# The conditioning's last six chunks on GpSimd, and two norms worked by halves of 128 tokens

**Profiler page.** One profiled execution on the slowest core, in us unless ns is written; L12 is line 12 of the kernel. 1 busy time (PEld: TensorE's weight loads), 2 busy tenths in 40 slices (PEclk: granted clock), 3 DMA queues, 4 the chain that ended last, 5 costly groups with the idle time before them and its releaser, 6 DMA issues.

```text
span 1170.9 us, 19162 instructions
## 1 busy us (share of the span) xinstructions
PE 951.2 (81%) x8405; PEld 725.5 (62%) x8405; DVE 504.5 (43%) x958; ACT 351.1 (30%) x688; POOL 47.8 (4%) x65
## 2 busy tenths in 40 slices
PE   2998999898999999699999887876665766565766
PEld 1776778557999987598898885443332433342433
DVE  2344578215888853666765653212111211111213
ACT  2231145304776743545554322100000100000101
POOL 3003411000000000000000010000000000000000
PEclk9999999898999999799999998978787978887979
DMA  9424463455546445544434388999999999999994
GB/s 294 135 93 144 170 239 137 177 193 179 190 159 215 159 168 214 216 144 145 144 145 144 142 311 323 427 428 427 427 428 427 428 428 426 427 428 427 427 429 199
DMA packets 80777, 314.99 MB, mean 269 GB/s; under 512 B 3247, under 2 KB 26960, under 8 KB 64176
## 3 DMA queue, kind: packets, MB, share of 16 engines
q1 hardware_dynamic: 78752, 309.01, 67.1%
q0 software_dynamic: 1344, 2.98, 1.2%
q10 hardware_dynamic: 592, 1.71, 0.4%
HBM read 312.63 MB, written 1.06 MB: 268 GB/s over the span
## 4 chain that ended last, share of the span: by engine, by line
PE 61%; DMA 25%; DVE 6%; ACT 4%; issue 2%; POOL 1%; ACTq 1%; SPq 1%; POOLq 0%; DVEq 0%
PE ps L435 60%; DMA w<-in_w_up 23%; DVE sp L1704 1%; DMA w<-in_w_in 1%; DMA w<-in_w_ada 1%; ACTq L2598 1%; DMA rows<-in_mem_k_norm 1%; SPq L2586 1%; PE ps L2357 0%; PE ps L1918 0%; ACT hts L2438 0%; DVE ht L1726 0%; ACT sp L1695 0%; PE ps L884 0%; ACT pr L971 0%
## 5 line engine op out<-in xcount | busy, mean ns | idle before, releaser
L435 PE MATMUL ps<-w,xg 128*32 128x256 f32 x2048 | 155.7, 471 | 115.5 <-DMA w<-in_w_up 109.5
L435 PE MATMUL ps<-hb,sp 128*128 128x256 f32 x1824 | 231.2, 288 | 6.6 <-DVE hb L1732 6.6
L435 PEld LDWEIGHTS ps<-hb,sp 128*128 128x128 f32 x1824 | 223.8, 192 | 13.6 <-DVE hb L1732 7.8
L435 PEld LDWEIGHTS ps<-w,xg 128*32 128x32 f32 x2048 | 86.8, 135 | 184.3 <-issue 163.0
L1704 DVE TENSOR_TENSOR sp<-w,sp 128x1024 fp32r<-128x1024 f32 (+1 forms) x124 | 145.2, 1203 | 63.4 <-ACT sp L1695 63.2
L1695 ACT ACTIVATE sp<-w 128x1024 fp32r<-128x1024 f32 (+1 forms) x124 | 122.2, 1037 | 54.2 <-PE ps L435 54.1
L2422 ACT ACTIVATE sgl<-ps 64x256 f32<-64x256 f32 x32 | 12.1, 378 | 337.4 <-PE ps L435 337.4
L2482 DVE TENSOR_TENSOR hh<-ps,sgl 64x256 f32<-64x256 f32 x32 | 13.6, 426 | 227.4 <-ACT sgl L2422 227.4
L2501 DVE TENSOR_TENSOR ost<-ps,g2b 32x256 f32<-32x256 f32 x128 | 53.8, 420 | 111.4 <-PE ps L435 108.4
L435 PE MATMUL ps<-w,hts 128*32 128x256 f32 x1024 | 68.0, 410 | 13.0 <-ACT hts L2438 11.4
L435 PE MATMUL ps<-ht,w 128*128 128x256 f32 (+1 forms) x288 | 69.1, 402 | 4.5 <-DMA w<-in_w_in 4.5
(11 more groups left out here) (363 smaller groups left out, 1106.5 us busy)
## 6 DMA issues: line engine op xcount, KB each, us to landing
w<-in_w_down SPq DMA_DIRECT2D x37, 2048.0 KB, 22.0
w<-in_w_gate SPq DMA_DIRECT2D x32, 2048.0 KB, 27.9
w<-in_w_up SPq DMA_DIRECT2D x32, 2048.0 KB, 32.5
w<-in_w_in SPq DMA_DIRECT2D x14, 2048.0 KB, 8.4
w<-in_w_ada SPq DMA_DIRECT2D x12, 2048.0 KB, 8.9
w<-in_w_up SPq DMA_DIRECT2D x22, 1024.0 KB, 6.5
w<-in_w_out SPq DMA_DIRECT2D x4, 2048.0 KB, 8.6
w<-in_w_mem_kv SPq DMA_DIRECT2D x1, 2048.0 KB, 9.2
```

The source lines that it names most:

```text
L435: return q.eng.matmul(o, l, r, start=start, stop=stop, skip_group_check=True)
```

**Timings so far.**

| what | before |
|---|---|
| median of the runs | 1169.91 us |
| the profiled execution: its time, its span | 1173.53 us, 1170.9 us |
| busy: PE, DVE, ACT, POOL | 951.2, 504.5, 351.1, 47.8 us |
| HBM read | 312.63 MB |
| from 226 to 258 us (output projection): PE busy | 31.55 of 32 us |
| from 468 to 486 us (norm 3): PE busy, DVE busy, ACT busy | 8.47, 11.83, 11.12 of 18 us |
| from 486 to 634 us (second block's projection): PE busy, DVE busy | 147.69, 96.98 of 148 us |
| GpSimd, one product of 128x512 (L776), one addition (L779) | 1031 ns, 1258 ns |

**Task.**

```python
# block 1 (256 tokens)
x = x + concatenate([out_a, out_b, out_m]) @ w_out
x = x + conv_ffn(rms_norm(x, ffn_norm_g), w_up, conv_w, conv_b, w_down)   # up 1024 -> 5632, down 2816 -> 1024
# block 2
mod = silu(c) @ w_ada + b_ada                        # 1024 -> 6144: 12 chunks of 512 columns
sh1, sc1, g1, sh2, sc2, g2 = split(mod, 6)
h = rmsnorm(x, norm1_g) * (1 + sc1) + sh1
q_m, k_m, v_m, q_d, k_d, v_d, gate_m, gate_d = split(h @ w_in)            # 1024 -> 5120
...                                                  # two attentions, merge with the gates
x = x + g1 * (merged @ w_out)
h2 = rmsnorm(x, norm2_g) * (1 + sc2) + sh2
x = x + g2 * hierarchical_moe(h2, ...)               # router, 32 experts
out = rmsnorm(x, final_g)
```

**Patch.** Chunks 6 to 11 of the conditioning go to GpSimd, which loads them itself in pieces of two or three rows of blocks into ring slot 1 and multiplies and adds them while the feed-forward runs. Up to the last weight chunk of the second block the ring has two slots (0 and 2). TensorE adds up the partitions of these six chunks near the end of the second block's projection. Norm 2's first half is transposed between the two chunks of the output projection's second half. Norm 3's first half is transposed before the last products of the down projection, its second half after three pieces of the next projection, whose first chunk is now the values (column order 2, 0, 1, 3, ...), which needs only 128 tokens at a time. The attention units start at pieces 28 to 69 instead of 20 to 65.

```diff
+        for i in range(6, 12):
+            name = ("ada", i)
+            chunks[name] = Chunk(name, [ada_rows(i, a, b) for a, b in ADA_ROWS[i]], 1, held[1], (s["ada_w"], 48 * (i - 5) + 16 * (i == 11)))
+            held[1] = name
+        ORD2 = (2, 0, 1, 3, 4, 5, 6, 7, 8, 9)
...
-            place(name, (2 + i) % 3, *parts)
+            place(name, 1 if name == ("out2", 1) else 2 - 2 * (i % 2), *parts)
...
+        FB = [(0, 1, 2, 3), (4, 5, 6, 7), (0, 1, 2, 3), (0, 1, 4, 5), (0, 1, 2, 3)]
...
-                    b = 4 * (n % 2) + 2 * h + k // 4
+                    b = FB[n][2 * h + k // 4]
...
+        def ada_late_gp(q, i):
+            e, ch = q.eng, chunks["ada", i]
+            o, done = lacc_of(i), 15 * (i - 5)
+            for z, ((a, b), (dst, src)) in enumerate(zip(ADA_ROWS[i], ch.parts)):
+                n, w = b - a, dst(ch.ap)
+                q.wait_ge(*(used(ch.before) if i == 6 and z == 0 else (s["ada_k"], done)))
+                e.dma_start(w, src).then_inc(ch.tok[0], 16)
+                q.wait_ge(ch.tok[0], ch.tok[1] - 16 * (len(ch.parts) - 1 - z))
+                for k in range(n):
+                    e.tensor_tensor(w[:, k, :], w[:, k, :], bc(cpv[:, a + k, 0:1], [128, 512]), MUL).then_inc(s["ada_k"], 1)
+                q.wait_ge(s["ada_k"], done + n)
+                if z:
+                    e.tensor_tensor(o, o, w[:, 0, :], ADD).then_inc(s["ada_k"], 1)
+                else:
+                    e.tensor_tensor(o, w[:, 0, :], w[:, 1, :], ADD).then_inc(s["ada_k"], 1)
+                done += n + 1
+                for k in range(2 if z == 0 else 1, n):
+                    q.wait_ge(s["ada_k"], done)
+                    e.tensor_tensor(o, o, w[:, k, :], ADD).then_inc(s["ada_k"], 1)
+                    done += 1
...
 def beside_pe(q):
-            ada_pe(q, 6)
-            yield
-            ada_pe(q, 7)
...
+            for i in (4, 5):
+                adasum_pe(q, i, take(q, i - 2))
+                free[i - 2] = [(s["ada"], i - 3)]
+                yield
...
-        def down_pe(q):
+        def down_pe(q, between):
...
+            for c in range(4):
...
             for h in range(2):
                 for z in range(2):
-                    q.wait_ge(s["split"], 2 * (32 + z) + 2)
+                    q.wait_ge(s["split"], 2 * (30 + z) + 2)
+                    t = part(4, h, z)
+                    if h:
+                        t.then_inc(s["half_mm"], 1)
+                if h:
+                    between()
+                q.wait_ge(s["split"], 2 * 32 + 2)
+                for z in range(2):
                     part(5, h, z).then_inc(s["dn_mm"], 1)
...
+        def mods2_pe(q):
+            b = take(q, 6)
+            for i in (6, 8):
+                adapair_pe(q, i, b[:, 4 * i - 24:4 * i - 16])
+            free[6] = [(s["ada"], 5)]
+            adaquarters_pe(q, take(q, 7)[:, 0:256])
...
-        A_AT = [20 + 3 * u if u < 8 else 44 + 3 * (u - 8) for u in range(NU)]
+        A_AT = [28 + 3 * u if u < 8 else 52 + 5 * (u - 8) // 2 for u in range(NU)]
+        SEQ = [(0, 0), (0, 1), (1, 0), (1, 1), (0, 2), (0, 3), (1, 2), (1, 3)] + [(g // 4, g % 4) for g in range(8, 84)]
...
 def proj2_pe(q):
-                h, part = g // 4, g % 4
+                h, part = SEQ[g]
+                if g == 3:
+                    feat_pe(q, 3, xn2, ft3, hs=(1,))
...
+                if g == 82:
+                    mods2_pe(q)
...
 tensor engine, vector engine
-            for _ in wout_pe(q, 1):
-                pass
+            for n, _ in enumerate(wout_pe(q, 1)):
+                if n == 1:
+                    feat_pe(q, 2, xn1, ft2, hs=(0,))
...
-            ada_pe(q, 8)
             feat_pe(q, 2, xn1, ft2, hs=(1,))
-            ada_pe(q, 9)
...
-            down_pe(q)
-            ada_pe(q, 10)
-            feat_pe(q, 3, xn2, ft3, hs=(0,))
-            ada_pe(q, 11)
...
+            down_pe(q, lambda: feat_pe(q, 3, xn2, ft3, hs=(0,)))
...
             xffn_ve(q, 0)
             norm_ve(q, 3, x, xn2, hs=(0,))
+            split_ve(q, 33)
+            q.wait_ge(s["md"], 1)
+            fshift_ve(q, 3, ht2, mods[:, 0:8], modc[:, 0:8], hb, (0,))
             xffn_ve(q, 1)
+            split_ve(q, 34)
             norm_ve(q, 3, x, xn2, hs=(1,))
-            q.wait_ge(s["md"], 2)
-            fshift_ve(q, 3, ht2, mods[:, 0:8], modc[:, 0:8], hb, (0,))
-            adagate_ve(q, 10, 2, 11)
-            split_ve(q, 34)
             fshift_ve(q, 3, ht2, mods[:, 0:8], modc[:, 0:8], hb, (1,))
-            adagate_ve(q, 11, 3, 12)
```

More of the change, by code:

```diff
@@ L177, in block_kernel @@
         RK = sb("rk", 27616, 192)
-        gb = [sb("g1b", 27808, 1024), sb("g2b", 28832, 1024)]
+        gb = [sb("g1b", 27808, 1024)]
+        gq = sb("g2q", 28832, 256)
         X = sb("x", 29856, 2048)
@@ L204, in block_kernel @@
         Zf = sb("zf", 50848, 1536)
-        msb = sb("msb", 52384, 512)
-        cpad = sb("cpad", 52896, 256)
+        cpad = sb("cpad", 52952, 256)
         Xm = sb("xmem", 41264, 2048)
@@ L239, in block_kernel @@
         ysq = sb("ysq", RB + 9216, 384)
-        acc = [sb(f"acc{i}", o, 512) for i, o in enumerate((43568, P1 + 2448, 44080, 47264, 47776, 48288))]
+        acc = [sb(f"acc{i}", o, 512) for i, o in enumerate((43568, 52384, 44080, 47264, 47776, 48288))]
         xn1 = sb("xn1", RB + 8192, 2048)
@@ L253, in block_kernel @@
         junk2 = sb("junk2", 51360, 1024)
+        lacc = slot[1][:, 1536:4096]
         Q = [sb(f"q{i}", 36000 + 1024 * i, 1024) for i in range(6)]
@@ L368, in ada_done @@
         def ada_done(i):
-            return (s["ada_d"], 8 * i) if i else (s["ada_k"], 15)
+            return (s["ada_d"], 8 * i) if 0 < i < NVEC else (s["ada_k"], 15 * max(i - 4, 1))
         def ada(i):
@@ L375, in block_kernel, with ada_rows @@
                                       (0, (("in", 3), wcols(w_in, 0, 512))), (1, (("kv", 0), wcols(w_kv, 0, 512))),
-                                      (2, ada(0)), (0, ada(1)), (2, ada(2)), (0, ada(3)), (1, ada(4)), (2, ada(5)), (0, ada(6)), (1, ada(7)),
-                                      (2, (("out", 0), wcols(w_o, 0, 512))), (0, (("out", 1), wcols(w_o, 512, 512))), (1, ada(8)), (6, ada(9))]:
+                                      (2, ada(0)), (0, ada(1)), (2, ada(2)), (0, ada(3)), (1, ada(4)), (2, ada(5)),
+                                      (0, (("out", 0), wcols(w_o, 0, 512))), (1, (("out", 1), wcols(w_o, 512, 512)))]:
             place(name, slot_no, part)
+        ADA_ROWS = {i: ((0, 3), (3, 6), (6, 8)) if i < 11 else ((0, 2), (2, 4), (4, 6), (6, 8)) for i in range(6, 12)}
+        def ada_rows(i, a, b):
+            return lambda sl: v(sl[:, 0:512 * (b - a)], b - a), w_ada[128 * a:128 * b, 512 * i:512 * i + 512].rearrange("(k p) n -> p k n", p=128)
+        for i in range(6, 12):
[3 more added lines that the diff above has]
+        ORD2 = (2, 0, 1, 3, 4, 5, 6, 7, 8, 9)
         late = [*[(("up", i), (wcols(w_up, 256 * i, 256), wcols(w_up, 2816 + 256 * i, 256, 2048))) for i in range(11)],
                 *[(("down", i), (wcols(w_dn[512 * i:min(512 * i + 512, 2816), :], 0, 1024),)) for i in range(6)],
-                *[(name, (part,)) for name, part in (ada(10), ada(11))],
-                *[(("in2", i), (wcols(w_in2, 512 * i, 512),)) for i in range(10)],
+                *[(("in2", i), (wcols(w_in2, 512 * c, 512),)) for i, c in enumerate(ORD2)],
                 (("pm", 0), (wcols(A["w_proj_moba_2"][0, :, :], 0, 1024),)), (("pd", 0), (wcols(A["w_proj_diff_2"][0, :, :], 0, 1024),)),
@@ L399, in block_kernel @@
             k = 4 if c < 5 else 2
-            halves += [(("down", c), chunks["down", c].ap[:, 0:1024 * k].rearrange("p (k n) -> p k n", k=k)[:, :, 512 * z:512 * z + 512]) for z in range(2)]
+            w = chunks["down", c].ap[:, 0:1024 * k].rearrange("p (k n) -> p k n", k=k)
+            halves += [(("down", c), w[:, :, 512 * z:512 * z + 512]) for z in range(2)] if c < 5 else [(("down", c), w)]
         for name, k in [(("in2", i), 8) for i in range(10)] + [(("pm", 0), 4), (("pd", 0), 4)] + [(("out2", i), 8) for i in range(2)]:
@@ L403, in block_kernel @@
             halves += [(name, chunks[name].ap.rearrange("p (k n) -> p k n", k=k)[:, :, n // 2 * z:n // 2 * z + n // 2]) for z in range(2)]
-        HALF0 = {"up": 0, "down": 22, "in2": 34, "pm": 54, "pd": 56, "out2": 58}
+        HALF0 = {"up": 0, "down": 22, "in2": 33, "pm": 53, "pd": 55, "out2": 57}
         def half_w(j):
@@ L413, in used @@
             if name[0] in HALF0:
-                return s["split"], 2 * (HALF0[name[0]] + 2 * name[1] + 2)
+                return s["split"], 2 * (HALF0[name[0]] + 2 * name[1] + (1 if name == ("down", 5) else 2))
             if name[0] == "in":
@@ L500, in feat_ve @@
                     q.wait_ge(s["npe"], 4 * n + i + 1)
-                    e.tensor_tensor(o, v(psum[4 * (n % 2) + i], 4), bc(gcol[:, k:k + 4].unsqueeze(2), [128, 4, 128]), MUL).then_inc(s[sem], 1)
-                    if parts is not None:
```

(145 more changed lines are left out.)

52 lines of the change are left out of this document (19 added, 33 removed).

**Forecast.** TensorE was taken as the limit until the experts' weight stream, from about 695 us, kept the DMA engines busy to the end. Savings 11 + 10.5 + 4 - 2 = 23.5 us gave 1147 us, 80% range 1137 to 1157.

**Effect.** New time over old: 1.0179, so slower.

The changed kernel takes 1196.72 us (median, 1182.56 to 1203.58) against 1172.48 us for the kernel before, run beside it (1168.35 to 1194.17): a ratio of 1.0179, 95% interval 1.0132 to 1.0226. It is slower, by 1.3 to 2.3%. The times of the changed kernel fall into two groups, 1182.56 to 1187.84 us (four of ten) and 1195.53 to 1203.58 (six), and those of the kernel before too, 1168.35 to 1174.14 us (eight of ten) and 1189.23 and 1194.17. The profiled execution has a time of 1201.45 us and a span of 1199.0 us.

What follows compares the result with a forecast made beforehand.

Steps and rivals of the forecast that it cites:

- GpSimd's 220 us of work fit beside the feed-forward: GpSimd's 48 products, 42 additions and 19 loads: some 220 us from 258 on, long done before the sums near 610.
- The other side: GpSimd's work slows VectorE by half in the up projection and what follows: some 50 us more, 1197 us; slower 0.05.
- Norm 2, 11 us saved: Between output projection and up projection: the 20.9 us hole shrinks to 9 to 10 us, 11 saved.
- Norm 3, 10 to 11 saved: Between down projection and next projection: of 17.8 us, 7 us of holes and transposes stay, 10 to 11 saved.
- Two conditioning chunks taken off TensorE beside the attention, 4 us: Two conditioning products woven in beside the attention cost TensorE some 5 us; about 4 of that should show as saved.
- The closing sums of the six chunks over the partitions, before the merge, 2 us: Added sums before the merge, near the end of the second block's projection: a cost of 2 us.
- Two ring slots are enough: Weight loads: two slots in place of three still leave a 2 MB load (under 9 us) inside an 11.6 us chunk.
- the end follows the experts' stream one for one: Experts' weight stream from about 695 us: bringing its start forward brings the end forward nearly one for one.

**Why the prediction was wrong.**

The main cause: GpSimd's 90 products and additions held up VectorE's instructions that ran beside them and, like them, read both inputs from SBUF. In the feed-forward a split of 128x1024, VectorE's step that gives the low part of the weights, took 1920 ns in place of 1222, VectorE fell behind TensorE, and the up and down projections grew by 39 us (127.6 to 160.6 and 61.4 to 67.7). That is more than the 34.4 us which the rest of the change saved. With the arithmetic left out and the loads kept, the kernel took 1146.99 us; with fills that only write in its place, 1144.75; with the change as it is, 1196.72; and with the arithmetic alone added to the kernel before, its up projection grew from 127.6 to 183.2 us.

The Trainium skill, SBUF — State Buffer, section "Who interferes with whom", states that a VectorE instruction with two SBUF inputs contends with a GpSimd instruction that reads SBUF, and not with one that only writes it. The runs agree on both sides: 1920 ns beside reading, 1221 ns beside writing. That it is the reading and not the arithmetic rests on the page, since the fills do neither. The same page, section "SBUF: two separate sides", also says that the later of the two is blocked for the other's whole instruction. GpSimd paid too: its products took 1501 ns on average and its additions 1806 to 1894, against 1031 and 1258 in the trace before, where VectorE was idle for most of the time beside them or took one of its inputs from PSUM. That a block lasts for the whole instruction no run here shows.

The stages explain 11.0 us (spans of 1181.9 and 1170.9) of the 24.2 us by which the median rose. The rest goes, as far as the traces tell, with a stretch of 42 us ahead of the up projection in which TensorE had half its clock: of two traces of the changed kernel the one with it has a span 17.1 us longer than the one without (1199.0 and 1181.9). Six of the ten times of the changed kernel are as long as that of the trace with it (1195.53 us and more), while of the ten times before only two stand apart above the others, by 15 us and more. With the arithmetic left out or replaced by fills, where the program ahead of the feed-forward is that of the changed kernel, it was one time of five and one of four. That the change makes this stretch more frequent is therefore not shown.

Point by point:

- *GpSimd's 220 us of work fit beside the feed-forward and so cost nothing.* This is the step that failed: it cost the feed-forward 39.2 us. That it would be done in time was right (the last addition ended at 531.7 us, the sums began at 658.9); that it was free was taken from GpSimd's own durations and from VectorE's 18% of slack in the up projection, and no row spoke for VectorE keeping its speed with a second reader beside it.
- *The other side: VectorE slowed, some 50 us more, 1197 us, at a chance of 5%.* This is the mechanism that came: a split took 1.57 times as long, and the feed-forward 39 us more. The condition was known and the price somewhat high; the chance was far too low. That the median of 1196.72 us meets the 1197 is luck, since some 13 us of it go with the stretch at half clock, which was no part of that reckoning.
- *Norm 2, 11 us saved.* From the start of the output projection to the start of the up projection it took 37.0 us in place of 50.1, so 13.1 were saved.
- *Norm 3, 10 to 11 saved.* From the end of the down projection to the end of the next projection 11.3 us were saved, with 2.85 us of wait left where a slow split stands before the second half's norm.
- *Two conditioning chunks taken off TensorE beside the attention, 4 us.* The sums there take 3.6 us in place of products and sums of 10.4, so 6.8 were saved; the attention also ended 3.2 us earlier in the trace of the changed kernel.
- *The closing sums of the six chunks over the partitions, before the merge, 2 us.* This term was mis-sized: they cost 5.9 us. The 32 matmuls of one column took 7.77 us, 243 ns each, where as many of the same shape at norm 2 took 3.63 us, 113 ns each. Their weight loads took 334 ns on average against 192. The clock is not the reason: it fell from 1.00 to 0.50 in the middle of them, and some ten went by in 2.0 us at the one and in 2.1 us at the other. They read the weights with a step of eight elements, the others side by side; that this is the reason is argued, not tried.
- *Two ring slots are enough, and the end follows the experts' stream one for one.* Both right: with two slots and the arithmetic left out the up projection took 127.6 us, and the experts' part took 451.9 us before and 452.6 after.

Taken together, the gains were about as large as forecast: with fills in place of the arithmetic the kernel took 0.9789 of the time before (0.9665 to 0.9913), some 25 us less, where 23.5 had been summed up.

**What to carry to other kernels.**

Before work is moved to an idle GpSimd, look at what VectorE does in that stretch: if its instructions have two SBUF inputs, as splits and convolution steps have, GpSimd's products and additions slow both engines, and VectorE's slack must cover that. Idle time of an engine is no measure of what its work will cost the neighbours. A trace may hold a hint: in the kernel before, GpSimd's one addition that began beside such an instruction of VectorE (at 135.98 us) took 1.53 us, the six ahead of it, with VectorE idle for most of their time, 1.26 us each. In the changed kernel's trace the same addition began after that instruction had ended and took 1.27.

**What the hardware showed that was not expected.**

GpSimd can be made busy beside VectorE without any loss: fills that kept it busy for 77 of 129 us (128x1536 at 1384 ns each) left the splits at 1221 ns, while products and additions of 128x512 raised them to 1920.

TensorE's granted clock stood at 0.50 (1.2 of 2.4 GHz) for 42 us in one trace of the changed kernel, from 195 to 237 us, and at 0.92 in the same place in another; ahead of the fall TensorE was busy 14.0 of 15 us, mostly in matmuls of 64 columns, and during it 40.6 of 42; in the other trace it was busy 13.5 of the same 15 us and the clock did not fall there. It rose again about the end of the sums just ahead of the output projection. The up projection began 20 us later than in the other trace. The trace with the arithmetic left out shows such a stretch (195 to 236 us), and so does that of the kernel before with the arithmetic added (190 to 222 us), ahead of that work, so it comes without the change too; what starts it stays open.
